# Attention in a two-layer block: the second head's probabilities are scaled on ScalarE instead of VectorE

**Profile.** The page is one execution under the profiler, slowest core; times in us unless marked ns, Lnnn a source line. Parts: engine busy times, 40 slices in busy tenths (PEclk is TensorE's granted clock), DMA queues, the critical chain, the costliest instruction groups (busy, mean ns, idle before and its releaser), DMA issues. The chain is left out here.

```text
span 1696.8 us, 19497 instructions
## 1 busy us (share of the span) xinstructions
PE 1490.6 (88%) x7748; PEld 1072.9 (63%) x7748; DVE 840.0 (50%) x1200; ACT 633.3 (37%) x848; POOL 372.2 (22%) x206
## 2 busy tenths in 40 slices
PE   6998998789999997799999987999889987977873
PEld 2565676567777774678888863788679973322322
DVE  3711665872132324689899866554764633100002
ACT  2422122182222225268778754432264431000003
POOL 0322332003222230110111003454226541000001
PEclk9899999799999998599999998899799997999996
DMA  9457211115555541589999973233216666999992
GB/s 338 141 181 277 85 64 50 36 33 201 187 185 187 185 151 39 225 328 410 407 406 404 393 271 125 75 125 124 85 35 227 221 246 225 419 422 422 422 386 87
DMA packets 120012, 374.46 MB, mean 221 GB/s; under 512 B 8271, under 2 KB 74001, under 8 KB 88945
## 3 DMA queue, kind: packets, MB, share of 16 engines
q1 hardware_dynamic: 109168, 334.58, 52.8%
q0 software_dynamic: 10752, 38.61, 6.1%
HBM read 356.39 MB, written 16.78 MB: 220 GB/s over the span
## 5 line engine op out<-in xcount | busy, mean ns | idle before, releaser
L725 POOL TENSOR_TENSOR w_lo<-ring,w_hi 128x1024 fp32r<-128x1024 f32 x120 | 301.4, 2518 | 599.6 <-ACT w_hi L1517 599.6
L842 PE MATMUL bank<-h_hi,w_hi 128*128 128x512 f32 (+1 forms) x768 | 272.0, 354 | 8.2 <-DVE h_lo L1842 6.3
L843 PE MATMUL bank<-h_hi,w_lo 128*128 128x512 f32 (+1 forms) x768 | 264.7, 345 | 0.0
L844 PE MATMUL bank<-h_lo,w_hi 128*128 128x512 f32 (+1 forms) x768 | 264.5, 344 | 0.0
L842 PEld LDWEIGHTS bank<-h_hi,w_hi 128*128 128x128 f32 x768 | 148.1, 193 | 51.2 <-issue 28.8
L844 PEld LDWEIGHTS bank<-h_lo,w_hi 128*128 128x128 f32 x768 | 148.2, 193 | 17.2
L843 PEld LDWEIGHTS bank<-h_hi,w_lo 128*128 128x128 f32 x768 | 148.4, 193 | 16.6 <-issue 1.2
L842 PE MATMUL bank<-w_hi,h_hi 128*128 128x512 f32 (+1 forms) x384 | 142.3, 371 | 9.8 <-DVE w_lo L2165 5.1
L844 PE MATMUL bank<-w_lo,h_hi 128*128 128x512 f32 (+1 forms) x384 | 138.9, 362 | 0.0
L843 PE MATMUL bank<-w_hi,h_lo 128*128 128x512 f32 (+1 forms) x384 | 138.8, 361 | 0.0
L1517 ACT ACTIVATE w_hi<-ring 128x1024 fp32r<-128x1024 f32 x120 | 125.1, 1052 | 34.5 <-PE bank L842 21.5
(11 more groups left out here) (295 smaller groups left out, 2800.1 us busy)
## 6 DMA issues: line engine op xcount, KB each, us to landing
ring<-in_w_in SPq DMA_DIRECT2D x52, 1024.0 KB, 5.1
ring<-in_w_down_e SPq DMA_DIRECT2D x36, 1024.0 KB, 15.8
ring<-in_w_up_e SPq DMA_DIRECT2D x34, 1024.0 KB, 7.8
mix<-in_w_gate_e SPq DMA_DIRECT2D x32, 1024.0 KB, 7.4
operands_plain<-in_w_gate_e SPq DMA_DIRECT2D x29, 1024.0 KB, 24.0
ring<-in_w_mod SPq DMA_DIRECT2D x24, 1024.0 KB, 7.1
mix<-in_w_mod SPq DMA_DIRECT2D x24, 1024.0 KB, 4.9
mix<-in_w_up_e SPq DMA_DIRECT2D x22, 1024.0 KB, 24.9
```

The lines of the kernel that those rows point to most:

```text
L725: pool.tensor_tensor(w_lo[:, slot], rview(raw, 8)[:, :, x * P:(x + 1) * P], w_hi[:, slot].bitcast(F32), ALU.subtract).then_inc(w_l, 1)
L842: first = mm(dst, stat[0], mov[0], start=start, stop=False)
L843: mm(dst, stat[1], mov[0], start=False, stop=False)
L844: return first, mm(dst, stat[0], mov[1], start=False, stop=stop)
```

**Timings so far.**

- median of 3 runs: 1696.5 us (1695.02 to 1698.93)
- profiled execution: time, span: 1698.54 us, 1696.8 us
- mean granted TensorE clock: 0.934
- PE busy: 1490.6 us (88%)
- DVE busy: 840.0 us (50%)
- ACT busy: 633.3 us (37%)
- POOL busy: 372.2 us (22%)

**Computes.**

```python
s_lat = jnp.einsum('bhrqd,bhrikd->bhrqik', q_g, k_g) * scale + bias
s_ctx = jnp.einsum('bhrqd,bhcd->bhrqc', qp_g, k_ctx) * scale
scores = jnp.concatenate([s_lat.reshape(...), s_ctx], axis=-1)      # 512 keys for latents
p = jax.nn.softmax(scores, axis=-1)
out = einsum(p_lat, v_g) + einsum(p_ctx, v_ctx)
# context tokens: softmax over 256 keys
```

**Change tried.** The helper `normed` is new on ACT: it scales the second head of unit v by its reciprocal row sum. ACT calls it behind the exponents of unit v+1 and ahead of the copies of unit v. DVE keeps the reciprocals and the scaling of the first head. The count of finished norms goes on in the order first head, second head: ACT waits for the first head's count, and DVE, before it scales the next unit's first head, for the second head's.

```diff
+                def normed(v):
+                    w = NT if units[v][2] == 0 else SEQ
+                    p = 2 * (v % 2) + 1
+                    act.wait_ge(a_nm[l], 2 * v + 1)
+                    A(prob[:, p, 0:w], prob[:, p, 0:w], ACT.Copy, scale=pstat[:, p, 2:3]).then_inc(a_nm[l], 1)
...
                     if v + 1 < U:
                         exps(v + 1)
                     if v < U:
+                        normed(v)
                         evac(v)
                     if v:
                         attended(v - 1)
...
                     link(V.reciprocal(pstat[:, p:p + 2, 2:3], pstat[:, p:p + 2, 1:2]))
-                    for h in range(2):
-                        V.tensor_scalar(prob[:, p + h, 0:w], prob[:, p + h, 0:w], pstat[:, p + h, 2:3], None, ALU.mult
-                                        ).then_inc(a_nm[l], 1)
+                    if v:
+
+                        dve.wait_ge(a_nm[l], 2 * v)
+                    V.tensor_scalar(prob[:, p, 0:w], prob[:, p, 0:w], pstat[:, p, 2:3], None, ALU.mult
+                                    ).then_inc(a_nm[l], 1)
```

**Outcome.** Run time went up by 0.66%.

| | before | after |
|---|---|---|
| median | 1695.76 us (6 runs) | 1707.22 us (6 runs, 1704.89 to 1709.64) |
| profiled execution: time, span | 1698.54, 1696.8 us | 1706.21, 1704.2 us |
| mean granted TensorE clock | 0.934 | 0.942 |
| attention of layer 0 | 46.82 us | 57.01 us |
| attention of layer 1 | 31.38 us | 34.70 us |

The ratio is 1.0066, with a 95% interval of 1.005 to 1.0081: 11.5 us slower. An attention is counted here from ACT's load of the exponents' table to the start of the last output copy. The two grew by 10.19 and 3.32 us, 13.5 together.

What follows compares the result with a forecast made beforehand. No engine is full in the attention; a serial ring of waits bounds it. Layer 1's 3.8 us and layer 0's 9.1 give 12.9, taken as 11 for row ends: 1707.5 us, between 1700 and 1712; slower 0.80.

Steps and rivals of the forecast that it cites:

- VectorE's wait for ACT's norm: Rival in the follow-ups: VectorE's new wait for ACT's count holds VectorE up; 1703 to 1710 us with norm first; no chance given.
- The ring of layer 1: Layer 1: exponents, norm, transposes, products, copy form one ring, 4.1 us a unit against 3.62; eight units lose 3.8 us.
- The norm on ACT: In the attention, ACT gains one norm of some 0.6 us a unit, judged by its 128x512 copies.
- Layer 0: Layer 0 attention: four units, two of them half-width context units, go from 11.32 to 13.6 us; four times, 9.1 us.
- The ends of the rows: Both attentions: units at the ends of the rows escape the ring, so 11 us is taken instead of 12.9.
- The delay reaches the end: Behind the attention: TensorE goes straight into the merge and nothing has work to draw forward, so the delay should reach the end.
- The other side: ACT's norm hides in its waits, VectorE alone sets the pace: 16 wide units save 7 us, 1689.5 us; faster 0.10.
- VectorE's relief: In the attention, VectorE loses one of two norms, 0.44 us a unit.

**Why the prediction was right, and which terms were off.**

The forecast was 1707.5 us, slower; 1707.22 was measured, 11.5 us above before. The main cause is the place of the new norm in ACT's order, not its work. There it closes a serial ring: ACT's exponents, ACT's norm, TensorE's second transposes, TensorE's products, ACT's output copy, and the next exponents. With the same instructions and the norm moved ahead of the exponents, the two attentions took 82.4 us instead of 91.7 and the kernel 1.0029 of before instead of 1.0066. With a copy of the same size at the same place that nobody waits for, the kernel took 1.0005 of before (0.9992 to 1.0018). VectorE's wait for ACT's norm is not the main cause: with TensorE's products put ahead of its transposes that wait was 8.8 us instead of 7.0, and still the two attentions took 84.2 us instead of 91.7.

- **The ring of layer 1.** Forecast 4.1 us a unit, measured 4.01. The 3.62 us before, read from one pair of units, were on the high side: the five whole intervals between output copies average 3.47 us before and 4.00 after, so a unit lost 0.54 us there and not the forecast 0.48. Its legs came out as reckoned: from output copy to the end of the exponents 1.62 us for 1.61, from the norm's start to the transposes 0.78 (forecast 0.6 + 0.16), from there to the output copy 1.73 for 1.74. The 0.1 us is the overlap of the norm with the read of the accumulator before it.
- **The norm on ACT.** Forecast near 0.6 us. The record shows 0.72, but the next ACT instruction begins 0.61 us after the norm's start. The Trainium skill's page "VectorE: DVE Perf Modes", section "The TRN2 errata — SBUF-src ops pay a fixed extra latency per instruction", gives ScalarE 224 cycles plus one for each element from SBUF at 1.2 GHz, an estimate of 0.61 us for 512 elements. This trace agrees with it as a distance between starts, not as a record's length.
- **Layer 0.** Forecast 13.6 us for four units, measured 13.43; before 11.32. Only this sum can be compared, not its terms of 4.1 us for a wide and 2.7 us for a context unit: the four intervals are 3.14, 3.14, 3.57 and 3.58 us, and each holds exponents, norm and products of different units.
- **The ends of the rows.** This term was wrong. I took 11 us instead of 12.9, since units at the ends should escape the ring. The attentions grew by 13.5 us, layer 0 by 10.2 (forecast 9.1), layer 1 by 3.3 (forecast 3.8). In layer 0 the ends did not escape: the twelve intervals in the middle grew by 6.35 us, the last three by 1.64, and the stretch before the first output copy by 2.20, a stretch in which TensorE's granted clock was also lower (0.65 for 0.81), so that this part need not be the ring's alone. In layer 1 they escaped in part: five intervals grew by 2.69 us, the last two by 0.54, the stretch before the first output copy by 0.09. That the total was hit so closely is in part luck. It rests also on the stretch between the attentions, which was 1.8 us shorter in the profiled execution, and which nothing in the forecast foresaw.
- **The delay reaches the end.** It does: from the last output copy to the end 442.87 us before, 442.78 after.
- **The other side.** I had priced VectorE's relief at up to 7 us. With the second norm left out altogether the attentions lost only 1.7 us and the whole kernel nothing measurable (1.0012, 0.9997 to 1.0027). In layer 0 VectorE's second norm is no bound, even though VectorE was busy 37.18 of 46.82 us. The forecast set out from the statement that no engine is full; in layer 1 VectorE was busy 7.00 of 7.24 us, and still the norm left out took only 1.21 us off that attention. It also took VectorE's relief as 0.44 us a unit, half of a row of two norms; with the norm left out VectorE's busy time in layer 1 fell from 26.08 to 22.93 us, 0.39 a unit.

The Trainium skill's page "Perfetto Trace Analysis", section "Optimizing Scalar/DVE Operations", says that offloading to Scalar may make sense if DVE is saturated. In layer 1 DVE was busy 7.00 of 7.24 us, so its condition held there. The traces show no gain from it at either place: with the norm ahead of the exponents two units in the middle took 6.54 us, but the attention of layer 1 as a whole 31.47 us for 31.38 before; behind the exponents two units took 8.01 us and the whole 34.70.

Open: what is left at the norm's other place (1.0029 of before). ACT's norm idles there for VectorE's first norm 6.9 us in 12 places, which is enough for the 4.2 us of stage time, but no kernel took this wait away, and 2.7 of the 6.9 us lie in layer 1, which was level with before. Open also: how much of the 2.20 us before layer 0's first output copy belongs to the clock.

**What to carry to other kernels.**

Before work is moved to an engine with idle time, write down what that engine does before and behind the new instruction, and who waits for it: an instruction that releases another engine must not stand behind long work that has nothing to do with it, when the next such work waits for that engine's answer. A balance of busy times does not show this: here no engine was busy more than 83% of a unit (6.66 of 8.01 us) and the mean unit was slower (4.01 for 3.62 us). Price the closed path from one instruction to the same one a unit later, leg by leg from the trace; it gave 4.1 us for 4.01.

**What was not expected of the hardware.**

In the three kernels where ACT does the norm, the stretch between the two attentions took 842.5 to 843.2 us; in the three where VectorE does it (one of them with a single norm), 844.8 to 845.6 us, at the same instructions. The granted clock over it is 0.95 in the first three and 0.94 in the others. With the norm ahead of the exponents:

```profile
377.11:1219.96 842.85, 785.28 (x3788) 608.24 (x3788) 495.04 (x570) 392.90 (x413) 194.53 (x110) 0.95 0.62 228
```

With the extra copy aside:

```profile
375.71:1221.28 845.57, 788.08 (x3788) 610.95 (x3788) 495.15 (x570) 393.25 (x414) 194.57 (x110) 0.94 0.62 227
```

Before layer 0's first output copy the clock differed too: 0.81 in the kernel before (8.94 us), 0.57 with the extra copy aside (9.86 us), 0.65 in the change (11.14 us).

This is one profile of each kernel, and why the clock differs was not tried.
